# Recurrent heads: near scores side by side in PSUM and spread by ScalarE, roots beside the next head's logs

### Which function is being tuned?

```python
def gla_chunked(q, k, v, logf, s0):
    tril = jnp.tril(jnp.ones((CHUNK_3, CHUNK_3), dtype=bool))[:, :, None]

    def step(state, inp):
        qc, kc, vc, fc = inp
        b = jnp.cumsum(fc, axis=2)
        o_inter = jnp.einsum('bhtd,bhde->bhte', qc * jnp.exp(b), state)
        rel = b[:, :, :, None, :] - b[:, :, None, :, :]
        decay = jnp.where(tril, jnp.exp(jnp.minimum(rel, 0.0)), 0.0)
        scores = jnp.einsum('bhtd,bhsd,bhtsd->bhts', qc, kc, decay)
        o = o_inter + jnp.einsum('bhts,bhse->bhte', scores, vc)
        ...

def mixer_merge(o_hg, g, ...):
    o = rmsnorm_3(o_hg.astype(g.dtype), gn_w) * jax.nn.silu(heads(g))
    ...
```

### What does the change do?

- The products of levels 0 to 4 and of the diagonal are written side by side: each strip of 32 keys goes to 32 columns per chunk, so a bank holds them in 128 columns in place of 512, and a pick reads and writes 128x128 into a small tile `near`, two of which take turns. The mask shrinks to 32 columns a level and is loaded by four DMAs.
- Once per head ScalarE spreads `near` into the score tile with four copies of 32 partitions (`spread_near`), for all heads but the last in slot 0 of the next head.
- The pick of slot 7 moves ahead of the next head's slot 0; fills move up: that of level 5 to slot 4, that of level 6 ahead of the clip, that of the next head's level 0 ahead of the state update in slot 7.
- The root is cut in two. For all heads but the last two its logarithm is taken behind the next head's logs in slot 5 and its exponential in slot 6; the mean product moves from slot 2 to slot 5 and from bank 7 to bank 0, the head output from slot 4 to slot 7.
- Several drains ahead of a semaphore increment are gone: the last operation increments it.
- The query copy of the next head stands ahead of its first exponential in slot 6.

```diff
@@ -2191,7 +2191,10 @@
                 act.wait_ge(kept_in, 32 * KEPT)
-                act.dma_start(arena[:, 74 * S:74 * S + 6 * P], d["gla_mask"]).then_inc(mask_in, 16)
+                for r in range(4):
+                    strip = slice(32 * r, 32 * r + 32)
+                    act.dma_start(arena[strip, 74 * S:74 * S + 192].rearrange("p (l n) -> p l n", n=32),
+                                  d["gla_mask"].rearrange("p (l n) -> p l n", n=P)[strip, :, strip]).then_inc(mask_in, 16)
                 gate_out_c(3)
@@ -2259,7 +2262,8 @@
                   for t in range(2)]
-            mask = arena[:, 74 * S:74 * S + 6 * P].rearrange("p (l n) -> p l n", n=P)
+            mask = arena[:, 74 * S:74 * S + 192].rearrange("p (l n) -> p l n", n=32)
+            near = arena[:, 74 * S + 192:74 * S + 448].rearrange("p (b c n) -> p b c n", b=2, n=32)
             ones_h = ones[:, 0:P]
@@ -2270,7 +2274,7 @@
                                                       sem("gla_sc_done"))
-            picked, copied = sem("gla_picked"), sem("gla_copied")
+            spread = sem("gla_spread")
             out_done, sq_done, var_done, rt_done = sem("gla_out_done"), sem("gla_sq_done"), sem("gla_var_done"), sem("gla_rt_done")
@@ -2278,6 +2282,8 @@
+            score_freed = {}
+
             def halves(ap, level):
@@ -2287,8 +2293,7 @@
             def outputs(pe, hd):
-                pe.wait_ge(picked, 6 * (hd + 1))
-                pe.wait_ge(copied, 2 * (hd + 1))
+                pe.wait_ge(spread, hd + 1)
                 pe.wait_ge(st_done, 2 * (hd + 1))
@@ -2302,7 +2307,7 @@
             def var_bank(hd):
-                return 7 if hd < KT - 1 else 2
+                return 0 if hd < KT - 2 else 7 if hd < KT - 1 else 2
@@ -2318,12 +2323,18 @@
-            def roots(act, hd):
+            def root_log(act, hd):
                 act.wait_ge(var_done, hd + 1)
                 b = var_bank(hd)
                 nc.scalar.activation(o_r, psum[:, b], ACT.Ln, bias=ccol("eps")).then_inc(bk_free[b], 1)
+
+            def root_exp(act):
                 act.drain()
                 nc.scalar.activation(o_r, o_r, ACT.Exp, scale=-0.5).then_inc(rt_done, 1)
+
+            def roots(act, hd):
+                root_log(act, hd)
+                root_exp(act)
@@ -2331,8 +2342,7 @@
                 dve.drain()
-                nc.vector.tensor_tensor(yg[:, hd], yg[:, hd], g_s[:, hd % 2], ALU.mult)
-                dve.drain().then_inc(head_done, 1)
+                nc.vector.tensor_tensor(yg[:, hd], yg[:, hd], g_s[:, hd % 2], ALU.mult).then_inc(head_done, 1)
@@ -2376,13 +2386,15 @@
                     bank_take(pe, b)
+                    score_freed[s] = bk_uses[b]
                     hd, i = divmod(s, NS)
...
                             key, query = level_strip(i, r)
-                            last = nc.tensor.matmul(psum[key, b, chunk(c)][:, query],
-                                                    lev[(s + 1) % 3][:, 0, chunk(c)][:, key], rhs[:, query],
+                            near_i = i < 5 or i == NS - 1
+                            to = psum[key, b, 32 * c:32 * c + 32] if near_i else psum[key, b, chunk(c)][:, query]
+                            last = nc.tensor.matmul(to, lev[(s + 1) % 3][:, 0, chunk(c)][:, key], rhs[:, query],
                                                     start=True, stop=True)
@@ -2426,7 +2438,7 @@
                         scores(NS * hd + i)
-                        if i == 2 and hd:
+                        if hd and i == (5 if hd + 1 < KT else 2):
                             mean_square(pe, hd - 1)
@@ -2470,6 +2482,8 @@
                     act.wait_ge(w_used, H0 + 8 * hd + UPTO["g"])
+                    if hd >= 2:
+                        act.wait_ge(head_done, hd - 1)
                     nc.scalar.activation(g_s[:, hd % 2], psum[:, 1], ACT.Silu).then_inc(bk_free[1], 1)
@@ -2488,8 +2502,7 @@
                     nc.scalar.activation(e_end[:, 0:4], rf[:, :, CH - 1], ACT.Exp)
-                    nc.scalar.activation(e_end[:, 4:8], total_b, ACT.Exp)
-                    act.drain().then_inc(kd_done, 1)
+                    nc.scalar.activation(e_end[:, 4:8], total_b, ACT.Exp).then_inc(kd_done, 1)
...
@@ -2513,7 +2526,8 @@
                     act.wait_ge(sc_done, s + 1)
-                    act.wait_ge(picked, 6 * hd + 5)
+                    if hd >= 2:
+                        act.wait_ge(out_done, hd - 1)
                     n = CH // w
@@ -2522,7 +2536,16 @@
                     last.then_inc(bk_free[b], 1)
-                    act.drain().then_inc(copied, 1)
+
+                def spread_near(hd):
+
+                    act.wait_ge(bk_free[3], score_freed[NS * hd + NS - 1])
+                    for r in range(4):
+                        strip = slice(32 * r, 32 * r + 32)
+                        last = nc.scalar.activation(
+                            sc[strip, hd % 2].rearrange("p (c n) -> p c n", n=CH)[:, :, strip],
+                            near[strip, hd % 2], ACT.Copy)
+                    last.then_inc(spread, 1)
@@ -2544,8 +2567,14 @@
                             copy_far(s - 1)
+                        if i == 0 and hd:
+                            spread_near(hd - 1)
+                        if i == 7 and hd + 1 == KT:
+                            spread_near(hd)
                         if i == 6:
                             keys(hd, 1)
+                        if i == 6 and hd + 1 < KT:
+                            query(hd + 1)
                         if i + 2 < NS - 1:
@@ -2558,7 +2587,9 @@
                             query_decays(hd)
-                        if i == 3 and hd:
+                        if i == 6 and hd and hd + 1 < KT:
+                            root_exp(act)
+                        if i == 3 and hd + 1 == KT:
                             roots(act, hd - 1)
@@ -2568,8 +2599,8 @@
                                 logs(hd + 1)
-                            if i == 6:
-                                query(hd + 1)
+                                if hd:
+                                    root_log(act, hd - 1)
                         elif i in (2, 5):
...
@@ -2655,15 +2684,15 @@
                     dve.wait_ge(sc_done, s + 1)
-                    if i == NS - 1:
-                        dve.wait_ge(copied, 2 * (hd + 1))
+                    if i:
+                        prior = s - 1 if i < NS - 1 else s - 3
+                        dve.wait_ge(bk_free[2 + prior % 2], score_freed[prior])
                     elif hd >= 2:
-                        dve.wait_ge(out_done, hd - 1)
+                        dve.wait_ge(spread, hd - 1)
                     nc.vector.copy_predicated(
-                        sc[:, hd % 2].rearrange("p (c n) -> p c n", n=P),
-                        mask[:, min(i, 5)].unsqueeze(1).to_broadcast([P, 4, P]).bitcast(mybir.dt.int32),
-                        psum[:, b].rearrange("p (c n) -> p c n", n=P)).then_inc(bk_free[b], 1)
-                    dve.drain().then_inc(picked, 1)
+                        near[:, hd % 2],
+                        mask[:, min(i, 5)].unsqueeze(1).to_broadcast([P, 4, 32]).bitcast(mybir.dt.int32),
+                        psum[:, b, 0:P].rearrange("p (c n) -> p c n", n=32)).then_inc(bk_free[b], 1)
@@ -2694,29 +2723,35 @@
                 dve.drain().then_inc(seeds, 1)
-                dve.wait_ge(mask_in, 16)
+                dve.wait_ge(mask_in, 64)
                 for hd in range(KT):
                     for i in range(NS):
                         s = NS * hd + i
-                        if i < NS - 2:
+                        if 1 <= i <= 4 or s == 0:
                             fill(s)
+                        if i == NS - 3:
+                            fill(s + 1)
                         if i == 0 and hd:
...
                             clip(hd + 1)
-                        if s and (i <= 5):
+                        if 1 <= i <= 5:
                             pick(s - 1)
                         if i == NS - 3:
-                            fill(s + 1)
                             diagonal(s + 2)
...
                             diff(s + 2)
+                        if i == 7:
+                            if hd + 1 < KT:
+                                fill(s + 1)
+                            pick(s)
                         if i == 4:
+                            fill(s + 1)
                             decayed_queries(hd)
-                            if hd:
-                                head_out(dve, hd - 1)
+                        if hd and i == (7 if hd + 1 < KT else 4):
+                            head_out(dve, hd - 1)
                         if i == 7:
@@ -2724,7 +2759,6 @@
                                 sums(hd + 1)
-                pick(NS * KT - 1)
             w_at[0] = END
```

(20 more changed lines are left out.)

### Where does the old version spend its time?

The page is one execution under the profiler, slowest core; times in us unless marked ns, Lnnn a source line. Parts: engine busy times, 40 slices in busy tenths (PEclk is TensorE's granted clock), DMA queues, the critical chain, the costliest instruction groups (busy, mean ns, idle before and its releaser), DMA issues.

```text
span 3154.3 us, 46476 instructions
## 1 busy us (share of the span) xinstructions
PE 3066.2 (97%) x17760; PEld 2424.7 (77%) x17760; DVE 1606.8 (51%) x2638; ACT 1063.5 (34%) x2187; POOL 1614.0 (51%) x909
## 2 busy tenths in 40 slices
PE   9999999999999999999999999999998999999998
PEld 7888797777775877777778877787776886878886
DVE  4771202334444055544522344537778997777732
ACT  2120312434334244444430123547777102221111
POOL 7675565555543444434467866640002554656664
PEclk9999999999999999999999999999999999999999
DMA  4232323444445222222346543323332221222221
GB/s 168 94 104 94 127 94 114 171 165 180 168 148 193 82 101 81 100 97 81 104 164 214 186 141 134 109 91 127 116 108 88 87 90 64 94 87 101 94 100 54
DMA packets 106928, 371.63 MB, mean 118 GB/s; under 512 B 11762, under 2 KB 13938, under 8 KB 106579
## 3 DMA queue, kind: packets, MB, share of 16 engines
q1 hardware_dynamic: 98784, 353.19, 32.2%
q10 hardware_dynamic: 7234, 12.98, 1.3%
q0 software_dynamic: 688, 2.49, 0.3%
HBM read 326.67 MB, written 39.32 MB: 116 GB/s over the span
## 4 chain that ended last, share of the span: by engine, by line
PE 32%; DVE 8%; DVEq 4%; ACT 3%; issue 2%; ACTq 1%; POOLq 1%
PE psum L317 9%; PE psum L319 9%; PE psum L318 9%; DVE psum L2961 2%; DVEq L2960 2%; DVE arena L2644 1%; PE psum L2141 1%; PE psum L2143 1%; PE psum L2142 1%; ACT arena L2478 1%; DVE arena L2662 1%; DVE arena L2632 1%; DVEq L2636 0%; PE psum L1733 0%; PE psum L1732 0%
## 5 line engine op out<-in xcount | busy, mean ns | idle before, releaser
L319 PE MATMUL psum<-arena_r,ring_r 128*128 128x512 f32 (+1 forms) x3344 | 1293.4, 387 | 0.0
L317 PE MATMUL psum<-arena_r,arena_r 128*128 128x512 f32 (+1 forms) x3096 | 1216.4, 393 | 16.8 <-POOLq L310 3.6
L318 PE MATMUL psum<-arena_r,arena_r 128*128 128x512 f32 (+1 forms) x3096 | 1193.1, 385 | 0.0
L307 POOL TENSOR_SCALAR arena_r<-ring 128x1024 fp32r<-128x1024 f32 x430 | 462.1, 1075 | 1339.7 <-PE psum L319 803.4
L309 POOL TENSOR_TENSOR ring_r<-ring,arena_r 128x1024 fp32r<-128x1024 f32 x430 | 1056.8, 2458 | 75.5 <-issue 62.2
L319 PEld LDWEIGHTS psum<-arena_r,ring_r 128*128 128x128 f32 x3344 | 630.7, 189 | 128.9
L317 PEld LDWEIGHTS psum<-arena_r,arena_r 128*128 128x128 f32 x3096 | 581.7, 188 | 153.7 <-issue 30.0
L318 PEld LDWEIGHTS psum<-arena_r,arena_r 128*128 128x128 f32 x3096 | 582.1, 188 | 116.2 <-issue 4.1
L992 DVE SCALAR_TENSOR_TENSOR arena<-arena,con,psum 128x256 f32<-128x256 f32 x64 | 30.8, 481 | 370.3 <-PE psum L914 370.3
L2961 DVE SCALAR_TENSOR_TENSOR psum<-arena,par,psum 128x512 f32<-128x512 f32 x215 | 152.0, 752 | 9.3 <-issue 0.4
L1553 DVE SCALAR_TENSOR_TENSOR arena<-arena,con,psum 128x128 f32<-128x128 f32 (+1 forms) x64 | 35.0, 548 | 226.1 <-PE psum L1403 226.1
(11 more groups left out here) (425 smaller groups left out, 3989.8 us busy)
## 6 DMA issues: line engine op xcount, KB each, us to landing
ring<-in_weights SPq DMA_DIRECT2D x535, 512.0 KB, 3.3
ring_r<-half_store SPq DMA_DIRECT2D x64, 512.0 KB, 4.0
half_store<-arena_r SPq DMA_DIRECT2D x32, 512.0 KB, 3.6
half_store<-ring_r SPq DMA_DIRECT2D x32, 512.0 KB, 4.5
gate_store<-arena ACTq DMA_DIRECT2D x14, 256.0 KB, 3.7
arena<-in_x_t SPq DMA_DIRECT2D x8, 256.0 KB, 5.1
arena<-arena ACTq DMA_DIRECT2D x16, 128.0 KB, 3.5
arena<-gate_store ACTq DMA_DIRECT2D x1, 2048.0 KB, 10.1
```

The costliest lines, as they stand in the source:

```text
L307: nc.gpsimd.tensor_scalar(hi_part(t), src, 1.0, 1.0, ALU.mult, ALU.mult)
L317: nc.tensor.matmul(out, w_hi, a_hi, start=start, stop=False)
L318: nc.tensor.matmul(out, w_hi, a_lo, start=False, stop=False)
L319: return nc.tensor.matmul(out, w_lo, a_hi, start=False, stop=stop)
```

### What were the times without the change?

| | us |
|---|---|
| median of 3 runs (3160.35 to 3163.25) | 3161.76 |
| the profiled execution's own time | 3156.05 |
| its span in the trace | 3154.3 |
| TensorE busy, whole span | 3066.2 (97%) |
| VectorE busy, whole span | 1606.8 (51%) |
| ScalarE busy, whole span | 1063.5 (34%) |
| the recurrent heads | about 2125 to 2448 in the trace |
| TensorE busy, 2125 to 2448 | 289.1 of 323 |
| VectorE busy, 2125 to 2448 | 250.7 of 323 |
| ScalarE busy, 2125 to 2448 | 241.7 of 323 |

### What happened to the run time?

The edit saved 1.3% of the run time.

The changed kernel takes 3118.53 us (median of 4 runs, 3117.59 to 3121.29) against 3161.06 us before: 42.5 us less, a ratio of 0.9867 with a 95% interval of 0.9855 to 0.9879. The profiled executions took 3156.05 us before and 3121.29 us after, a low one of before beside the highest of after, so the two traces are 34.7 us apart and not 42.5; of this the heads give 38.4 us, and the changed kernel's trace had come to the heads 3.6 us later, in stages that the change does not touch.

What follows compares the result with a forecast made beforehand. VectorE and ScalarE taking turns were held to bound a head, above TensorE's floor of 32.3 us. At -4.1 us a head, six heads give 25 us and the end heads 3: 3161.8 - 28 = 3134 us, range 3122 to 3150.

Steps and rivals of the forecast that it cites:

- the floor: Recurrent heads: no head much below 32.3 us, which is 37.7 less 3.5 waiting for fills and 1.9 of half clock.
- The sum per head: Regular head: -4.0 root, -1.2 picks, +0.5 spread, +0.6 returning logarithm and exponential; -4.1 us, to 33.6 us.
- The picks at -1.2 us: VectorE's picks, a quarter of the columns: six save 2.4 us, about half between clip and next head's first fill.
- The flushes behind differences and fills at nothing: Drains on VectorE behind differences and fills: the forecast gave their removal no term.
- The clock at nothing: TensorE's half-clock stretch in a head: about 1.9 us, taken off the lower bound, with no term in the saving.
- The earlier fills at nothing: VectorE, clip to next head's first fill: moving one fill and a state update shortens the scores' wait; no separate size.
- The root at a net -3.4 us: Variance root on ScalarE's path: -4.0 us with two table loads removed, +0.6 for the logarithm and exponential coming back.
- the 1.3 us of arithmetic: Root beside the next head's logs on ScalarE: needs no table load of its own, about 1.3 us of arithmetic stays.
- the spread's +0.5 us: Four small ScalarE copies a head: 1.2 us busy, mostly in idle time, so +0.5 us in the sum.
- The heads at the ends at 3 us: Head 0 and the last head, whose root stays where it was: 3 us saved together.
- The way to slower: Mean product behind ScalarE's first gate sigmoids, head output delaying differences: 1.5 us a head net loss, 3171 us; slower chance 0.06.

### Why was the prediction right in kind and wrong in size?

A head below is the distance between two loads of ScalarE's sigmoid table in neighbouring heads. Its VectorE half runs from the clip of the gates on VectorE to ScalarE's exponential for the next head's third level, its ScalarE half from there to the next clip.

**What bounds a head: the floor right, the path short of one engine.** The prediction held that VectorE and ScalarE set a head's 37.7 us by taking turns, and that TensorE's own work would allow 32.3 us. The changed kernel's head takes 32.39 us with TensorE busy for all of it at a granted clock of 1.00, so the 5.3 us gained in a regular head are all that there was to take. But before, TensorE was on the path too: 12.4 us of a head's chain of waits ran through its score products and projections, part of them at half clock behind the wait for a fill.

**The sum per head: wrong.** It had -4.0 us for the root, -1.2 for the picks, +0.5 for ScalarE's four copies that spread the scores and +0.6 for the logarithm and exponential that come back, together -4.1 us, so 25 us for six heads and 28 us in all, 3134 us. Measured were 42.5 us, outside the range (3122 to 3150 us). These terms failed:

- The picks at -1.2 us. They were priced by a 128x128 operation of 348 ns and without the flush behind each (the drain that carried the semaphore increment), and half of them were thought to be off the path. A pick holds VectorE for 0.19 us where it held it for 0.86 us: 4.0 us a head, 1.6 us more than the 2.4 us priced. With wide picks put back alone the kernel takes 3139.4 us, 20.9 us more, and 2.2 us a head.
- The flushes behind differences and fills at nothing; the sum has no term for them. Each costs VectorE 0.20 to 0.27 us, 17 a head. Put back alone they cost 13.8 us by the medians (15.8 by the ratios to the kernel before), 1.6 us a head.
- The clock at nothing. The prediction took the half-clock stretch, 1.9 us a head, off the floor but not off the head's time. TensorE's work on a head took 34.2 us before at a mean clock of 0.95 and 32.4 us after at 1.00, and before, the half-clock stretch lay on the path. What it costs shows with root and fills both put back: heads with the same waits of TensorE (2.6 to 2.7 us) took 35.25 us at 1.00 and 36.82 us at 0.95.
- The earlier fills at nothing. The prediction said that they shorten the wait for the scores and left that out of the sum. Put back alone they cost 1.2 us a head and 16.0 us in all, of which 6.6 us lie in the last head.
- The root at a net -3.4 us, too much. It shortens the ScalarE half of a head by 3.3 to 4.0 us, but takes the head output (0.75 + 0.69 us) into the VectorE half, which grows by 1.5 to 1.9 us. Moved alone in the kernel before it saves 1.3 us a head and 2.3 us in all (ratio 0.9987 to 1.0005); put back alone in the changed kernel it costs 2.5 us a head and 16.9 us in all. The prediction named the move of the head output, but priced it nowhere in the sum, and of the 1.3 us of arithmetic that it says stays it took back 0.6 without a reason.

That the errors partly cancel, the root too high and the rest too low or absent, is luck; the spread's +0.5 us (1.2 us busy on ScalarE) was not measured apart.

**The heads at the ends at 3 us: too low.** In the traces the first head's start gives 2.2 us, the six distances between heads 32.9 us (6.4 of them the last), the stretch behind them 3.4 us.

**The way to slower did not come.** It was that the mean product stands behind ScalarE's gate sigmoids and that head output delays the next differences. The changed kernel's TensorE has no wait in a regular head; the mean product (1.05 us) starts right behind the scores of slot 5. The delay by head output is real but small: with the root moved alone ScalarE waited 5.24 us for the next differences in place of 4.09, and the head was 1.3 us shorter even so.

**Main cause.** VectorE's part of the change, narrow picks, no flushes and earlier fills, shortens the ring of waits through VectorE, ScalarE and TensorE, and with it TensorE's waits and half-clock stretches, enough for 25.5 of the 42.5 us by itself, measured with the root put back (3135.4 us, a head 34.9 us at full clock). The move of the root adds the other 16.9 us, most of it only behind that part: alone it gives 2.3 us. There it relieves ScalarE but loads VectorE, the clock stays at 0.95, and of 10.8 us gained up to the last head's gates 6.9 us are lost behind them, part of it where VectorE's operations meet GpSimd's weight splits. The parts do not add up: put back one at a time, root, fills, wide picks and flushes lose 16.9, 16.0, 20.9 and 13.8 us, 67.6 us together, more than the 42.5 us that they bring. With any one of them put back a regular head takes 33.5 to 34.9 us; all are needed for TensorE's 32.4 us. The earlier query copy and the earlier last pick were in all of these kernels, and what they bring by themselves was not measured.

The Trainium skill, "ScalarE: Activation LUTs", section "What ACT_TABLE_LOAD costs", puts a change of table at 1283 ns and a drain of about 1380 ns behind it, 2.66 us in all. The trace agrees with the load (1283 ns), not with the rest: before, the load ahead of the root's logarithm began at 2232.90 and the logarithm itself at 2234.19, so a change cost 1.29 us.

### What carries over to other kernels?

Where engines hand work back and forth, cut the repeating stretch at the handovers and measure each engine's share; moving work pays by what it takes from one share less what it adds to the other. Follow the whole chain of waits first: here the third engine, TensorE, was on it as well, and a wait of its own cost it the full clock. Take an operation's price from start to start of its neighbours, flush included, not from its busy time. A part that gives nothing alone can be the one that another part needs, so measure it both alone and last, and compare with the busy time of the engine that will bound next.

### What did the runs show of the hardware?

- A flush with the semaphore on it costs VectorE 0.20 to 0.27 us between two operations, and an increment on the last operation nothing that shows: 0.33 us from a 128x256 operation to the next start, 0.53 us with the flush. The Trainium skill, "VectorE: DVE Perf Modes", section "The DRAIN you can't avoid", says that a semaphore on each operation costs nothing extra. The trace agrees for increments: 0.33 us to the next start behind a difference with one, 0.34 us behind the one ahead of it, which has none.
- A masked copy of 128x128 out of PSUM is busy for 300 ns, but the next operation starts 0.19 us after its start; one of 128x512 is busy for 740 ns.
- TensorE's granted clock kept its full level through heads with single waits of 1.1 us (with the fills or the root put back) and 2.1 us (with the wide picks put back), and had a mean of 0.95 in heads with one of 1.9 us (kernel before) or 3.1 us (root moved alone). With root and fills both put back, heads with the same longest wait of 2.5 us came at 1.00 and at 0.95. So the longest wait alone does not tell which; what does stays open. At the lower level a projection's matmuls follow each other every 0.43 us, at the upper every 0.23 us.
- A VectorE operation of 128x256 that is busy for 0.42 us took 2.65 us when it fell on a GpSimd operation of 2.42 us that began 0.04 us earlier (root moved alone), and 2.62 us in the kernel before beside one of 2.39 us.
